# Making the context half of a two-sequence scan beside an earlier gather stage

### What is the reference?

```python
def mlstm_mixer(h_ctx, h_lat, w_in, conv_w, conv_b, ig_b, fg_b, norm_g, w_out, need_ctx_out):
    def project(h):
        p = h @ w_in
        qk = jax.nn.silu(dwconv_centred(p[..., :2 * nq], conv_w, conv_b)).astype(f32)
        q = heads(qk[..., :nq], A_HEADS) * (A_DK ** -0.5)
        k = heads(qk[..., nq:], A_HEADS)
        v = heads(p[..., 2 * nq:2 * nq + nv].astype(f32), A_HEADS)
        o = p[..., 2 * nq + nv:2 * nq + 2 * nv]
        ...
        return fwd, bwd, o
    cf, cb, o_ctx = project(h_ctx)
    lf_, lb, o_lat = project(h_lat)
    ...
    y_ctx, y_lat = run_bidirectional(scan, scan, cf, lf_, cb, lb, state0)
    ...
    out_ctx = finish(y_ctx, o_ctx) if need_ctx_out else None
    return out_ctx, finish(y_lat, o_lat)
```

### What was edited?

The first scan is split. `FirstScan` (norm results to q, k, v, gates, convolution, gate scans) and `ScanHeads` (the units) exist once for either half, and the context half hands its final gate state on in four small columns (`state`). `ContextBeside` runs the context half in slots of the gather loop: slot numbers say at which step an item is queued on each engine. The latent half (`latent_scan`) stays behind the gathers, and the 20 modulation tiles move from between its projections to between its units. The projection weights are loaded twice: once (slots 0 and 1) for the context, once for the latent half. The selection of experts is taken one step per gather step as before, but runs through to the last head without pause, and ends at step 118 at the latest.

```diff
     modulations(0, FIRST_MODS)
+    tiles("ctx_gates", d["mlstm_w_in_2"][0], 3072, 3104)
+    tiles("ctx_in", d["mlstm_w_in_2"][0], 0, 3072)
     tiles("a_gates", d["mlstm_w_in_2"][0], 3072, 3104)
-    for q in range(6):
-        tiles("a_in", d["mlstm_w_in_2"][0], 512 * q, 512 * q + 512)
-        modulations(FIRST_MODS + 4 * q, min(FIRST_MODS + 4 * q + 4, len(ada)))
+    tiles("a_in", d["mlstm_w_in_2"][0], 0, 3072)
+    modulations(FIRST_MODS, len(ada))
...
+class ScanHeads:
+    BLOCKS = ((((0, 0, 256, 0), (1, 128, 128, 0)),
+               ((1, 0, 256, 128), (0, 0, 128, 0))),
+              (((0, 0, 256, None), (1, 0, 256, None), (2, 0, 256, 0), (3, 128, 128, 0)),
+               ((0, 0, 256, None), (1, 0, 256, None), (3, 0, 256, 128), (2, 0, 128, 0))))
...
+class ContextBeside:
+    NORM, TURN, STORE = 26, {36: (0, 4), 40: (4, 8)}, {38: (0, 4), 42: (4, 8)}
+    MODS = {20: 0, 23: 1, 26: 2, 29: 3}
+    GAINS = 35
+    FIRST_UNIT, PERIOD = 134, 6.5
...
+        for a in range(2):
+            w = weights(k, n0 + a, 512)
+            for b in range(4):
+                items.append((47 + 2 * (4 * a + b),
+                              tile([(w[:, c, b * P:(b + 1) * P], ht[:, c, :]) for c in range(C)], T, n0 + a,
+                                   dst=scan.raw[:, 4 * a + b, 2:2 + T])))
+        for a in range(2, 6):
...
+                at = 64 + 4 * (2 * (a - 2) + t) if a < 4 else 120 + 3 * (2 * (a - 4) + t)
...
+        begin = [at + int(self.PERIOD * n) for n in range(len(self.heads.UNITS))]
+        self.maxima_at = {b - 2: n for n, b in enumerate(begin)}
+        self.score_at = {b - 1: n // 2 for n, b in enumerate(begin) if n % 2 == 0}
+        self.exponents_at = {b: n for n, b in enumerate(begin)}
+        self.exp_at = {b + 2: n for n, b in enumerate(begin)}
+        self.weigh_at = {b + 3: n for n, b in enumerate(begin)}
+        self.out_at = {b + 5: n for n, b in enumerate(begin)}
+        self.finish_at = {b + 8: n for n, b in enumerate(begin)}
+        self.conv_at = {52 + 2 * c: c for c in range(C)}
...
 def peer_experts(k):
...
     def context(sp):
         sp.wait_ge(rows.turned, rows.PAIR * rows.UNITS)
-        sp.dma_start(k.cx, k.dram["ctx_2"][0].rearrange("(a p) d -> p a d", p=P)).then_inc(cx_loaded, 16)
-        sp.wait_ge(cx_loaded, 16)
+        sp.dma_start(k.cx, k.dram["ctx_2"][0].rearrange("(a p) d -> p a d", p=P)).then_inc(ctx.cx_loaded, 16)
+        issue(k, sp, k.stage["a_in"] + 1)
...
     def tensor_part(pe):
...
             last.then_inc(out_done, 1)
-            if n % G == G - 2:
-                a = n // G - 2
-                if 0 <= a < FIRST_MODS:
-                    mods.tensor(pe, a)
...
+            ctx.tensor(pe, n + LAG)
+            ctx.tensor(pe, n + LAG + 1)
...
     def scalar_part(act):
...
+                ctx.scalar(act, n + LAG)
+                ctx.scalar(act, n + LAG + 1)
...
     def vector_part(dve, stored):
...
-        for h in range(PEER_HEADS):
-            ahead = sel.head(dve, h + 1, scored) if h + 1 < PEER_HEADS else iter(())
-            for n in range(PER * h, PER * h + PER):
...
+        ahead = (step for h in range(1, PEER_HEADS) for step in sel.head(dve, h, scored))
+        for n in range(N):
...
+            if n >= G and n % G == 1:
+                ctx.vector(dve, n)
+                weigh(n // G - 1)
+            elif not ctx.vector(dve, n):
+                next(ahead, None)
...
+            if n == 118:
+                for _ in ahead:
+                    pass
...
+def latent_scan(k):
...
+    norm_transpose(k, "a_norm", [k.x[:, t, :] for t in range(TT)], xn, ht, [gains_of(k, 0, 0)[0]], n0 + SLOTS - 1,
+                   clear=k.behind)
...
+    gemm(k, "a_in", tiles, evac, n0 + 6 + SLOTS, beside=convolve, between=logs_and_silus, after=(decays, columns))
+
+    heads = ScanHeads(k, scan, "lat_scan", (8192, 9088, 14336), 0, 2, 3)
+    mods = Modulations(k, 20992, FIRST_MODS, Modulations.TILES, (5, 6), k.ps[:, 7, :])
...
+            for n, (h, d) in enumerate(heads.UNITS):
+                if n + 1 < N:
+                    heads.tensor_maxima(pe, n + 1)
+                heads.tensor_out(pe, n)
+                if n + 1 < N and d == 1:
+                    heads.tensor_score(pe, h + 1)
+                for a in mods_of(n):
+                    mods.tensor(pe, a)
...
+        @block.sync
+        def _(sp):
+            issue(k, sp, k.stage["a_out"] + SLOTS)
```

More of the change, by code:

```diff
@@ L173, in place_loads @@
     rounds, last = [0] * SLOTS, [None] * SLOTS
-    first, mods = k.stage["a_gates"], k.stage["ada"]
+    first, mods = k.stage["a_in"] + 1, k.stage["ada"]
     for n in range(len(k.loads)):
-        s = (n - first) % SLOTS if n >= first else n % 2 if n >= mods else n % EARLY
+        s = (n - first + 2) % SLOTS if n >= first else n % 2 if n >= mods else n % EARLY
         k.slot_of.append(s)
@@ L242, in issue @@
 def issue(k, eng, upto):
-    upto = min(upto, len(k.loads) if k.peer_done else k.stage["a_gates"])
+    upto = min(upto, len(k.loads) if k.peer_done else k.stage["a_in"] + 1)
     for n in range(k.issued, upto):
@@ L316, in _, with norm_transpose @@
             pool.wait_ge(made, 7)
-def norm_transpose(k, name, tiles, xn, ht, affine, upto=0, needs=None):
+def norm_transpose(k, name, tiles, xn, ht, affine, upto=0, needs=None, clear=None):
     nc = k.nc
@@ L363, in _ @@
         def _(sp):
+            if clear:
+                sp.sem_clear(clear)
             issue(k, sp, upto)
@@ L1145, in __init__ @@
         self.wide = work(k, 5184, 64)
-        self.index = work(k, 18432, 512).bitcast(I32).rearrange("p (s h m) -> p s h m", s=2, h=H)
+        self.index = work(k, 18480, 512).bitcast(I32).rearrange("p (s h m) -> p s h m", s=2, h=H)
         self.sums, self.inv = k.small[:, 0:TT], k.small[:, 16:16 + TT]
@@ new lines, with __init__, places, weight @@
+class ScanHeads:
+    BLOCKS = ((((0, 0, 256, 0), (1, 128, 128, 0)),
[3 rows of a table added]
+    UNITS = [(h, d) for h in range(A_HEADS) for d in range(2)]
+    def __init__(self, k, scan, name, weights_at, score_bank, max_bank, out_bank):
+        self.k, self.scan, self.half = k, scan, scan.half
+        self.width = 384 if self.half == 0 else 896
+        self.wt = [work(k, at, self.width) for at in weights_at]
+        self.score_bank, self.max_bank, self.out_bank = score_bank, max_bank, out_bank
+        self.den, self.inv = k.small[:, 192:194], k.small[:, 196:198]
+        self.s_full, self.m_full, self.t_ready, self.e_ready, self.masked, self.w_ready, self.n_full, self.y_done = (
+            k.sem(f"{name}_{s}") for s in ("scores", "maxima", "exponent", "exp", "masked", "weights", "num", "out"))
+    def places(self, d):
+        at = 0
+        for kt, q0, n, diag in self.BLOCKS[self.half][d]:
+            yield kt, q0, n, diag, at
+            at += n
+    def weight(self, n):
+        return self.wt[n % len(self.wt)]
+    def score_of(self, kt, q0, n):
+        return self.k.ps[:, self.score_bank + kt // 2, T * (kt % 2) + q0:T * (kt % 2) + q0 + n]
+    def max_of(self, n):
+        return self.k.ps[:, self.max_bank, 0:T]
+    def out_of(self, n):
+        return self.k.ps[:, self.out_bank + n % 2, 0:2 * (A_DV + 1)].rearrange("p (t d) -> p t d", t=TT)
+    def tensor_score(self, pe, h):
+        scan = self.scan
+        if h:
+            pe.wait_ge(self.w_ready, 2 * h)
+        else:
+            pe.wait_ge(scan.scaled, 1)
+        off, c = A_DK * (h % 2), h // 2
+        q = scan.qk[self.half][off:off + A_DK, c, 0:T]
+        for kt in range(2 * self.half + 2):
+            key = scan.qk[kt // 2][off:off + A_DK, 4 + c, P * (kt % 2):P * (kt % 2) + P]
+            last = pe.matmul(self.score_of(kt, 0, T), key, q, start=True, stop=True)
+        last.then_inc(self.s_full, 1)
+    def tensor_maxima(self, pe, n):
+        h, d = self.UNITS[n]
+        if n:
+            pe.wait_ge(self.t_ready, n)
+        pe.matmul(self.max_of(n), self.k.ident[0:16, 8 * d + h:8 * d + h + 1].to_broadcast([16, P]),
+                  self.scan.fb, start=True, stop=True).then_inc(self.m_full, 1)
+    def tensor_out(self, pe, n):
+        h, d = self.UNITS[n]
+        pe.wait_ge(self.w_ready, n + 1)
+        if n >= 2:
+            pe.wait_ge(self.y_done, n - 1)
+        w = self.weight(n)
+        for t in range(TT):
+            terms = [(kt, at + t * P - q0) for kt, q0, m, _, at in self.places(d) if q0 <= t * P < q0 + m]
+            for j, (kt, a) in enumerate(terms):
+                last = pe.matmul(self.out_of(n)[:, t, :], w[:, a:a + P], self.scan.v[kt // 2][:, kt % 2, h, :],
+                                 start=(j == 0), stop=(j == len(terms) - 1))
+        last.then_inc(self.n_full, 1)
+    def scalar_exp(self, act, n):
+        act.wait_ge(self.t_ready, n + 1)
+        act.activation(self.weight(n), self.weight(n), ACT.Exp).then_inc(self.e_ready, 1)
+    def mask(self, eng, n, step):
+        h, d = self.UNITS[n]
+        eng.wait_ge(self.e_ready, n + 1)
```

(204 more changed lines are left out.)

447 lines of the change are left out of this document (257 added, 190 removed).

### What did one profiled run look like?

One profiled execution on the slowest core, in us unless ns is written; L12 is line 12 of the kernel. 1 busy time (PEld: TensorE's weight loads), 2 busy tenths in 40 slices (PEclk: granted clock), 3 DMA queues, 4 the chain that ended last, 5 costly groups with the idle time before them and its releaser, 6 DMA issues. The chain is left out here.

```text
span 3355.4 us, 26450 instructions
## 1 busy us (share of the span) xinstructions
PE 2368.0 (71%) x9734; PEld 1129.8 (34%) x9734; DVE 1281.3 (38%) x2449; ACT 466.5 (14%) x921; POOL 797.5 (24%) x919
## 2 busy tenths in 40 slices
PE   6946797745555555699885688888859956556564
PEld 3534335511211111244453433323335443222222
DVE  3367344777877776330354301101131052000002
ACT  1212101111011011211111120000010131000000
POOL 2324433677777777000120000000000000000000
PEclk9976798866766767899767799999979977887676
DMA  8977998899999999567102149999952201999996
GB/s 305 368 292 243 377 389 294 322 348 390 381 347 365 365 370 377 203 251 261 40 1 100 51 160 409 410 410 410 410 196 101 100 0 51 389 409 409 409 410 244
DMA packets 287186, 953.43 MB, mean 284 GB/s; under 512 B 21233, under 2 KB 22385, under 8 KB 286961
## 3 DMA queue, kind: packets, MB, share of 16 engines
q1 hardware_dynamic: 175474, 549.48, 42.1%
q0 software_dynamic: 111616, 402.71, 32.2%
HBM read 883.96 MB, written 68.16 MB: 284 GB/s over the span
## 5 line engine op out<-in xcount | busy, mean ns | idle before, releaser
L411 PE MATMUL ps<-big 128*128 128x512 f32 (+3 forms) x2032 | 769.4, 538 | 27.4 <-ACT big L1411 6.2
L1981 PE MATMUL ps<-big 128*32 128x256 f32 (+1 forms) x4608 | 604.0, 534 | 219.5 <-DMA big<-in_moe_w_up_dram 85.7
L1331 PE MATMUL ps<-big 128*128 128x512 f32 x512 | 380.9, 891 | 328.0 <-DMA big<-in_peer_v_dram,big 233.8
L411 PEld LDWEIGHTS ps<-big 128*128 128x128 f32 (+1 forms) x2032 | 384.2, 192 | 406.2 <-issue 382.8
L1981 PEld LDWEIGHTS ps<-big 128*32 128x32 f32 (+1 forms) x4608 | 243.1, 136 | 562.2 <-issue 283.0
L1389 DVE SCALAR_TENSOR_TENSOR big<-big 128x1024 f32<-128x1024 f32 x256 | 313.0, 1226 | 158.3 <-DMA big<-peer_rows,big 140.6
L1283 POOL DMA_INDIRECT big<-in_peer_v_dram,big x256 | 299.5, 1170 | 100.7 <-issue 75.9
L1331 PEld LDWEIGHTS ps<-big 128*128 128x128 f32 x512 | 125.1, 267 | 581.3 <-issue 519.7
L1276 POOL DMA_INDIRECT big<-peer_rows,big x256 | 267.7, 1046 | 101.2 <-issue 75.9
L2058 DVE TENSOR_TENSOR big<-big,ps 128x512 f32<-128x512 f32 (+1 forms) x32 | 17.8, 555 | 715.3 <-PE ps L1981 687.1
L580 POOL DMA_DIRECT2D peer_rows<-big x256 | 149.5, 591 | 325.7 <-DVE big L592 303.4
(11 more groups left out here) (289 smaller groups left out, 1891.0 us busy)
## 6 DMA issues: line engine op xcount, KB each, us to landing
big<-in_moe_w_gate_dram SPq DMA_DIRECT2D x64, 2048.0 KB, 23.5
big<-in_moe_w_up_dram SPq DMA_DIRECT2D x64, 2048.0 KB, 23.5
big<-in_moe_w_down_dram SPq DMA_DIRECT2D x64, 2048.0 KB, 23.7
big<-in_peer_u_t_dram POOLq DMA_DIRECT2D x64, 1024.0 KB, 11.5
peer_rows<-big POOLq DMA_DIRECT2D x256, 256.0 KB, 6.9
big<-in_ada_w_dram SPq DMA_DIRECT2D x24, 2048.0 KB, 17.9
big<-in_w_in_dram SPq DMA_DIRECT2D x8, 2048.0 KB, 19.8
big<-in_ret_w_in_dram SPq DMA_DIRECT2D x8, 2048.0 KB, 19.8
```

The costliest lines, as they stand in the source:

```text
L411: last = pe.matmul(bank(i), lhsT, rhs, start=(j == 0), stop=(j == len(t.pairs) - 1))
L1331: last = pe.matmul(k.ps[:, 4 + 2 * t + half, :], diag[n // 2 % 4], v_buf[n % NV][:, 512 * half:512 * half + 512], start=(n < PER and n % G ...
L1981: last = pe.matmul(k.ps[q * M:q * M + M, bank, 0:W], lhsT(kc), w4[s][:, c, q * W:q * W + W], start=(kc == 0), stop=(kc == C - 1), skip_gro ...
```

### How fast was the old version?

| what | value |
|---|---|
| time | 3366.82 us, median of 3 runs (3358.13 to 3374.71) |
| profiled execution | 3357.09 us, its span 3355.4 us |
| PE, DVE, ACT, POOL busy | 2368.0, 1281.3, 466.5, 797.5 us |
| last gather step's sum added to `x` | 1358.15 us |
| norm of the first scan begins (DVE) | 1362.98 us |
| its first projection (PE) | 1384.05 us |
| DMA, 1500 to 1530 us (projections) | share 0.65, 238 GB/s; PE busy 30.00 of 30 us, clock 1.00 |
| DMA, 1680 to 1710 us (heads) | share 0.00; PE busy 28.21 of 30 us, clock 0.54 |

### What happened to the run time?

The edit saved 4.4% of the run time.

The changed kernel takes 3217.88 us (median of four runs, 3214.18 to 3222.0) against 3366.26 us: 0.956 of the time before, 95% interval 0.954 to 0.958, so 148 us less.

| stretch | before, us | after, us | difference |
|---|---|---|---|
| start to first expert gather | 598.19 | 598.84 | +0.7 |
| gathers, to the last addition to `x` | 759.96 | 808.74 | +48.8 |
| to the first projection (norm, transposes) | 25.90 | 15.40 | -10.5 |
| projections, to the first matmul of the heads | 240.05 | 93.28 | -146.8 |
| heads, to the finish | 157.70 | 123.65 | -34.1 |

What follows compares the result with a forecast made beforehand. DMA was taken to bound the gathers (97% busy, 369 GB/s), engines the first scan. 176 us off the chain, less 40 us of transfers and 20 us of stalls, gave 116 us net: 3250 us, 8 in 10 between 3185 and 3310 us.

Steps and rivals of the forecast that it cites:

- 148 us less for this stretch: Projections behind the gathers: halved to about 90 us, with 57 us of modulations moved out, so 148 us less.
- The prediction's net gain: Whole kernel: 176 us off the chain, less 40 us of transfers and 20 us of stalls, 116 us net.
- the gain of the heads: Heads behind the projections: sixteen units at 128 us instead of roughly 148 us, 20 us less.
- the cost of the gathers: Expert gathers: 40 us for added transfers plus 20 us allowed for stalls.
- Two tiles instead of four: Norm before the first projection: only the latent half's two tiles remain, about 8 us less.
- the 148 us that the prediction read from windows: Heads before the change: roughly 148 us, in which PE is busy 118 us.
- sixteen units of 8.9 us: Heads: each unit needs about 5.3 us of PE plus 1.25 modulations of 2.85 us, about 8.9 us together.
- its hint that a denser stream raises the clock: Heads: units take less than 8.9 us if the denser stream raises the clock; sixteen units put at 128 us.
- 40 us for about 15 MB of additional transfers: Gathers: second copy of projection weights, latent gates and first tile, at 369 GB/s of a saturated resource, costs 40 us.
- 20 us of stalls: Gathers: context work fits PE and DVE idle time on average but stands in order in their queues; 20 us allowed.
- The rival: Gathers: low-clock PE tiles delay buffer-freeing matmuls; 0.8 us per step, 205 us lost, near 3395 us; chance of slower 0.05.

### Why was the prediction right?

**The main cause.** The kernel became 148 us faster because TensorE's projections behind the gathers went from 240.1 to 93.3 us: the context half of the products is made while the gathers wait for transfers, and the modulations moved into the heads. The prediction said 148 us less for this stretch; the traces show 146.8. That this is also the whole gain is a coincidence: the gathers grew by 48.8 us, and shorter heads (34.1 us) and a shorter norm (10.5 us) nearly made up for it. The prediction's net gain was 116 us; it put the gain of the heads 14 us too low and the cost of the gathers 11 us too high, both to the same side. With the modulations put back between the projections, and the context half left beside the gathers, the kernel took 3251.5 us, beside 3210.9 us for the full change and 3358.6 us before in the same job. So the context half, with the selection of experts that was moved along with it, brought 107 us, and then the place of the modulations 41 us.

**The norm.** Two tiles instead of four were put at 8 us less; from the last addition to the first projection it is 10.5 us less. About 2 us of that are two operations on the gains, which stood ahead of the norm and are now made beside the gathers.

**The heads.** Predicted 20 us less, measured 34 us, for two reasons. The stretch before was 157.7 us from its first matmul to the finish, not the 148 us that the prediction read from windows. And a unit with its modulations took 123.65 / 16 = 7.7 us, not 8 us. At the prices of the kernel before, sixteen units of 8.9 us would have been 142 us; the prediction took 14 us off for its hint that a denser stream raises the clock, and the hint was right: with the modulations taken out of the heads again, the granted clock was 0.67 there and the heads' own products took 83.3 us; with them it was 0.94 and the same products took 59.2 us. So 60 us of added TensorE work lengthened the heads by 25 us. The levels of the clock are 1.2 and 2.4 GHz, and 0.67 and 0.94 are mixtures of both. Without the modulations the engine was idle for 12.9 us before its 128x129 products, with them for 3.5 us. The Trainium skill, "TensorE: Matmul & The Clock Gate", Part 1, says that a clock gate follows how busy TensorE has been recently. These two traces agree, with 81.82 us busy of 98.20 at 0.67 and 113.72 of 123.65 at 0.94. But the busy share by itself does not tell the clock: in the heads of the kernel before, TensorE was busy 28.21 of 30 us (1680 to 1710 us) at 0.54. Whether the filled gaps or the kind of the added products raised the clock was not tried.

**The cost in the gathers: size nearly right, split not.** The prediction allowed 60 us: 40 us for about 15 MB of additional transfers at 369 GB/s, as if the DMA engines bounded every step, and 20 us of stalls. The gathers grew by 48.8 us and moved 15.05 MB more. But with 8.4 MB of the context's weights not loaded they shrank by 10 us and not by the 23 us that this price gives, and none of it where the loads had been: from 760 to 900 us VectorE is busy 136 of 140 us, and without the loads the rate only fell from 383 to 325 GB/s. So a DMA share near 1 before the change did not mean that every added byte would cost time after it: the change had made VectorE a second limit in the first half. If all of the 10 us are put down to the bytes, which is not shown, the 15 MB cost some 18 us (an estimate), not 40, and some 31 us are left for waits and for work that stands in order in the queues, not 20. So the near hit of the sum is partly luck.

Most of the growth, 37.6 us, lies in the first 128 of 256 steps, where VectorE is now busy 358 of 404 us instead of 282 of 366. The prediction has no term for the larger part of this: the selection of experts, which the change runs without pause, takes 125 us of VectorE there instead of 72, while the context's own work takes some 34 (sums over single records). Two places on VectorE are shown by experiment: a wait of 15 us for the context's load, whose removal took steps 16 to 32 from 64.9 to 49.7 us, and the context's convolution, whose shortening took steps 48 to 64 from about 57 to 50 us. But these gave the whole gathers back only 7 and 3 us, and 3 us is no more than the same code differs by: behind each, steps took longer again, with the queues at 400 GB/s and VectorE busy 48.0 of 49.7 us in the first case. DMA and VectorE are both near full, and relief of one runs into the other. Not settled: what the gathers would take with the selection at its old pace, which was not tried (the first 16 steps, 6 us longer in every version, have 25 us of it instead of 17 and no context work on VectorE), and the second half, where identical code took 368 to 374 us, the version without the loads 361 and the one without context units 358.

**The rival.** The way to a slower kernel, inserted TensorE tiles that hold back the gather buffers and cost 205 us, did not come. Cutting the context's projections to an eighth and leaving out all its units gave the gathers back 13 us, a small part of the 205 us and a quarter of the 48.8 us. GpSimd, which refills the buffers, waited 17.6 us for TensorE to free one (3.1 us before), although TensorE's busy share rose from 56% (426.18 of 759.96 us) to 64%.

### What carries over to other kernels?

Work that does not depend on the bounded stage is best moved there when it uses the engine that bounds the next stage; price the next stage by its rows first, since there the gain was exact here (148 us said, 146.8 measured). Price the cost by the pace of single steps and not by one resource's mean share: this stage at 97% DMA had VectorE close behind as a second limit, and removing one of the two gave back less than its price. Count what else the change moves: here the selection brought the pacing engine more work into the first half than the context did. A wait for a load that stands in the stream which paces the stage costs the stage (15 us in its 16 steps, 7 us over the whole); place it after the load has landed.

### What did the runs show of the hardware?

Adding TensorE work to a stretch at a low granted clock shortened the work that was already there. In the heads of the latent half, 224 records of 128x129 took 389 ns each at a granted clock of 0.67 and 292 ns at 0.94, with the modulations as the only addition to TensorE's stream; so 60 us of added work cost 25 us. A high busy share does not imply the high clock: 28.21 us busy of 30 ran at 0.54 in the heads of the kernel before.

A DMA share near 1 did not price bytes: from 760 to 900 us in the gathers, 8.39 MB less lowered the rate from 383 to 325 GB/s and the time of the steps not at all, while VectorE was busy 136 of 140 us.
